# Four transfers of 1024 columns for each unit of a streamed weight

### Which function is being tuned?

```
h   = rmsnorm(x, norm_mix_pre)
a, gate, z, xbc, dt = split(h @ w_in)                     # 2048 x 5136
u   = silu(layernorm(causal_conv31(a * sigmoid(gate))))   # 1024 channels
xs, B, C = split(silu(causal_conv4(xbc)))
y   = ssd_chunked(xs, softplus(dt + bias), -exp(a_log), B, C) + xs * d
y   = grouped_rmsnorm(y * silu(z)) * ssd_norm_w           # 1024 channels
x   = x + rmsnorm(concat[u, y] @ w_out, norm_mix_post)    # 2048 x 2048
h   = rmsnorm(x, norm_ffn_pre)
f   = (silu(h @ w_gate) * (h @ w_up)) @ w_down            # 2048 x 5632, 5632 x 2048
x   = x + rmsnorm(f, norm_ffn_post)
```

### Which lines change?

Each transfer of a unit is cut into transfers of 1024 columns, all on the same queue and the same semaphore; the value that TensorE waits for counts all of them. A unit of 4096 columns has four, one of 3072 three, one of 2048 two, one of 1024 one. A piece reads 4 KB from each row of the unit, at the unit's own stride.

```diff
+PIECE = 1024
...
+        def pieces(n):
+            return stream[n][1] // PIECE
+
+        def landed(n):
+
+            return 16 * sum(pieces(m) for m in range(n % SLOTS, n + 1, SLOTS))
...
             for n, (src, size) in enumerate(stream):
                 if n >= SLOTS:
                     sp.wait_ge(multiplied, n - SLOTS + 1)
-                sp.dma_start(ring[:, n % SLOTS, 0:size], src).then_inc(unit_loaded[n % SLOTS], 16)
+                for at in range(0, size, PIECE):
+                    sp.dma_start(ring[:, n % SLOTS, at:at + PIECE], src[:, at:at + PIECE]).then_inc(unit_loaded[n % SLOTS], 16)
...
-                pe.wait_ge(unit_loaded[n % SLOTS], 16 * (n // SLOTS) + 16)
+                pe.wait_ge(unit_loaded[n % SLOTS], landed(n))
```

### Where does the old version spend its time?

How to read it: one execution, slowest core, us unless ns; L and a number is a source line. 1 busy time by engine, 2 the same in 40 slices (tenths; PEclk the granted TensorE clock), 3 DMA queues, 4 the chain that set the end, 5 groups by cost and what they waited for, 6 DMA issues and landing times.

```text
span 611.2 us, 5545 instructions; the slowest of 8 cores (601.2 to 611.2 us)
## 1 busy us (share of the span) xinstructions
PE 385.5 (63%) x2541; PEld 171.0 (28%) x2541; DVE 63.5 (10%) x117; ACT 54.3 (9%) x107; POOL 5.5 (1%) x26
## 2 busy tenths in 40 slices
PE   2899999999954655546346364654544564545555
PEld 2758667687611101000011010111101221212222
DVE  1241111574301000000000000000000000000001
ACT  4232112211401100000000000000000100000000
POOL 3000000000000000000000000000000000000000
PEclk9999999999986657567776766576777557566658
DMA  8999999999999999999999999999999999999981
GB/s 263 336 338 335 333 341 340 332 340 338 339 339 342 321 341 342 339 345 336 344 337 342 336 341 338 341 335 335 343 343 342 340 342 333 342 336 342 337 287 47
DMA packets 15583, 200.49 MB, mean 328 GB/s; under 512 B 1732, under 2 KB 2244, under 8 KB 2632
## 3 DMA queue, kind: packets, MB, share of 16 engines
q1 hardware_dynamic: 15120, 199.50, 96.5%
q10 hardware_dynamic: 440, 0.64, 0.3%
HBM read 199.87 MB, written 0.26 MB: 327 GB/s over the span
## 4 chain that ended last, share of the span: by engine, by line
DMA 69%; PE 29%; ACT 1%; DVE 1%; issue 0%; DVEq 0%; SPq 0%
DMA ring<-in_w_ffn 36%; DMA ring<-in_w_down 22%; PE ps L766 14%; DMA ring<-in_w_out 5%; PE ps L744 5%; DMA ring<-in_w_end 4%; PE ps L942 3%; PE ps L884 2%; DMA x_rows<-in_x_win 2%; PE ps L821 1%; PE ps L754 1%; PE ps L789 1%; ACT x_t L356 0%; ACT xs_t L345 0%; PE ps L721 0%
## 5 line engine op out<-in xcount | busy, mean ns | idle before, releaser
L942 PE MATMUL ps<-ring,h_t 128*32 128x512 f32 (+1 forms) x768 | 140.2, 873 | 128.4 <-DMA ring<-in_w_ffn 127.6
L884 PE MATMUL ps<-ring,hid_t 128*32 128x256 f32 x704 | 71.8, 575 | 61.7 <-DMA ring<-in_w_down 59.0
L942 PEld LDWEIGHTS ps<-ring,h_t 128*32 128x32 f32 x768 | 26.3, 143 | 239.3 <-DMA ring<-in_w_ffn 188.4
L766 PE MATMUL ps<-x_t,ring 128*128 128x256 f32 x384 | 84.7, 380 | 0.0
L766 PEld LDWEIGHTS ps<-x_t,ring 128*128 128x128 f32 x384 | 72.4, 190 | 12.0 <-issue 2.5
L884 PEld LDWEIGHTS ps<-ring,hid_t 128*32 128x32 f32 x704 | 29.6, 153 | 104.2 <-DMA ring<-in_w_down 56.4
L681 DVE TENSOR_TENSOR hidden<-ps,silu_gate 128x512 f32<-128x512 f32 (+1 forms) x3 | 1.9, 646 | 268.7 <-PE ps L942 268.7
L744 PE MATMUL ps<-ring,x_t 128*64 128x512 f32 x128 | 28.3, 595 | 0.0
L475 ACT ACTIVATE silu_gate<-ps 128x512 f32<-128x512 f32 (+1 forms) x3 | 1.7, 562 | 243.7 <-PE ps L942 243.7
L884 PE MATMUL ps<-ring,y_t 128*32 128x512 f32 x64 | 11.8, 878 | 12.5 <-DMA ring<-in_w_out 12.5
L572 DVE SCALAR_TENSOR_TENSOR xs_t<-x_pad,par,xs_t 128x256 f32<-128x256 f32 x24 | 11.6, 484 | 47.7 <-ACT x_pad L378 47.2
(11 more groups left out here) (149 smaller groups left out, 145.6 us busy)
## 6 DMA issues: line engine op xcount, KB each, us to landing
ring<-in_w_ffn SPq DMA_DIRECT2D x32, 2048.0 KB, 47.2
ring<-in_w_down SPq DMA_DIRECT2D x20, 2048.0 KB, 47.5
ring<-in_w_ffn SPq DMA_DIRECT2D x16, 1536.0 KB, 35.5
ring<-in_w_glu SPq DMA_DIRECT2D x8, 2048.0 KB, 38.1
ring<-in_w_out SPq DMA_DIRECT2D x8, 2048.0 KB, 34.9
ring<-in_w_blocks SPq DMA_DIRECT2D x6, 2048.0 KB, 34.0
ring<-in_w_z SPq DMA_DIRECT2D x4, 2048.0 KB, 29.8
ring<-in_w_c SPq DMA_DIRECT2D x2, 2048.0 KB, 34.2
```

What stands on the lines that cost most here:

```text
L766: last = pe.matmul(ps[:, block_bank(m), 0:WIN], w[:, b, k, :], x_t[:, k, :], start=(k == 0), stop=(k == KC - 1))
L884: last = pe.matmul(tile(bank, j)[:, 0:width], chunk, w[:, i, j, b, :], start=(first and i == 0), stop=(final and i == len(chunks) - 1))
L942: last = pe.matmul(tile(pass_banks(i)[g], j)[:, 0:width], h_t[:, k, :], w[:, q, g, j, :], start=(k == 0), stop=(k == KC - 1))
```

### How long did it take before?

| what | value |
|---|---|
| time, median of 3 runs | 608.82 us (605.8 to 620.16) |
| the profiled execution, span of its slowest core | 611.2 us |
| spans of the 8 cores | 601.2 to 611.2 us |
| PE busy | 385.5 us (63%) |
| DVE, ACT busy | 63.5 us (10%), 54.3 us (9%) |
| DMA moved | 200.49 MB, mean 328 GB/s |
| packets | 15583; under 8 KB: 2632 |
| chain that ended last | DMA 69%, PE 29%, ACT 1%, DVE 1% |

### Did it help?

New time over old: 1.0396, so slower.

The changed kernel takes 630.25 us, median of 4 runs (629.61 to 631.69), against 607.31 us for the kernel before on the same chip (605.76 to 620.16). The ratio is 1.0396, 95% interval 1.0363 to 1.0429: slower by 4.0%, some 23 us. Ratios are of fast executions: one of a kernel that is over 1.5% slower than its fastest, as 620.16 us here and 616.02 us in a later run, is left out.

A forecast was written before the change was run, and what follows sets the result against it. The prediction took the weight stream, with DMA engines full at 340 GB/s, as the bound. Issues stayed hidden and added packets fitted the slack, so it counted 0 to 3 us more: 610 us, range 602 to 626.

The forecast's parts named there:

- The weight stream bounds the kernel, and nothing starts earlier: From 320 to 420 us DMA is always busy at 340 GB/s; the change moves no fewer bytes and starts nothing earlier.
- Four issues stay hidden: On SyncE, four issues cost about 2.1 us of a unit's 6.2 us, hidden behind eight slots of the ring.
- 35200 more packets: On the DMA engines, rows mostly of 16 KB become rows of 4 KB, adding 35200 packets, 2200 for each of 16 engines.
- An engine could do 16 KB in 630 ns, is held to 771 by something shared, and so the three added packets have 141 ns to hide in: In the weight stream, a shared limit leaves each engine 141 ns for each 16 KB, 47 ns for each added packet.
- About 22 ns for a packet, from the landing of a small load: Estimated packet cost: a load of 64-byte rows, 128 packets for each engine, landed some 3 us behind the activations.
- The way to slower (packet cost not overlapped, 48 us): If engines set the rate, 2200 x 22 ns = 48 us come on top, 657 us; slower by over 2%: chance 0.2.

### Why was the prediction wrong?

The change made the kernel slower by 22.9 us, 630.25 against 607.31, where 0 to 3 us were forecast. The main cause: cutting each row of 16 KB into four of 4 KB gives every DMA engine 2200 more packets. By its undisturbed times each adds about 8 ns to its engine, and most of this adds to the time, because the engines are full: their busy share was 0.9 or more in 38 of 40 slices of the span. With one transfer for each unit as before and only the packets shortened to 4 KB, the kernel took 621.73 us against 605.89, 15.8 us more. With pieces contiguous in memory and packets halved again to 2 KB it took 649.42 against 604.87. With four transfers for each unit and packets left at 16 KB it took 603.96 against 604.87. So about 16 of the 23 us are the packets' length, and none that can be measured are the number of transfers. The remaining 7 to 8 us go with the read pattern: with each piece contiguous in memory, everything else as in the change, the kernel took 621.63 us and not 630.25.

- *The weight stream bounds the kernel, and nothing starts earlier.* Right. The DMA share stayed at 1.00 in the stretch 320 to 420 us while TensorE worked about half of it, and no gain came.
- *Four issues stay hidden.* Right in the outcome: four transfers of whole 16 KB rows cost nothing. The 2.1 us for four issues were too few, though: an issue took 1.27 us in the median, up to 4.29, and SyncE came to 40% of the chain that ended last. That share is time in which SyncE waits for room in the queue: in runs with contiguous pieces an issue of 512 KB took 1.27 us in the median and one of 256 KB 0.67, with as many packets in each.
- *35200 more packets.* Right, and 4400 packets of 4 bytes came along, the completions, one for each engine and added transfer. At 9 ns they are 2.5 us of an engine's records.
- *An engine could do 16 KB in 630 ns, is held to 771 by something shared, and so the three added packets have 141 ns to hide in.* This is the step that failed. The 630 was nearly right, an undisturbed packet took 611 ns, but 771 ns is a mean of unlike packets. In the kernel before at least a quarter of the 16 KB packets took no more than 611 ns and were not held at all, the median was 661, and the slowest tenth took 1091 or more. The added packets did not use up the wait: beyond the undisturbed time 16 KB waited 152 to 162 ns on average whether they came as one packet (162, 159 and 152 in three runs), as four of 4 KB (158, 154, 152) or as eight of 2 KB (156). The 25 ns that four packets add to a row came on top.
- *About 22 ns for a packet, from the landing of a small load.* Too large: undisturbed packets of 1 to 16 KB lie on 9 ns plus 37 ns for each KB. The load was misread too: in the trace it came as 128 packets of 1 KB, 8 for each engine and 46 ns each in the median, not as 128 packets of 64 bytes for each engine. Its 3 us behind another load are no price of a packet.
- *The way to slower (packet cost not overlapped, 48 us).* The mechanism happened, the size was off: 2200 x 8.4 ns = 18.4 us in place of 2200 x 22. With the added completions the undisturbed sum is 20.9 us. The 22.9 us that were measured hold the read pattern too, so the two are near each other in part by luck: with the read pattern taken away 15.7 us were left of the 20.9.
- *No term for the read order.* Skipping 12 KB behind each 4 KB was not counted. It was worth 7 to 8 us. This is a term that the sum left out.

The Trainium skill, page "DMA: Bandwidth & Descriptors", section "Why small descriptors are slow (HBM only)", tells of a fixed overhead of about 3 cycles for each packet beside one cycle for each 32 bytes. By that page's figures a packet of 4 KB would lose 3 of 131 cycles, an estimate of 2.3%. The trace agrees in kind and shows more: 9 of 159 ns, 5.7%.

Not settled: what holds the slow packets, and why reading 4 KB out of every 16 costs time; of its 7 to 8 us, 5 were found in longer packets. Nor is it settled what a short queue costs. With packets of 16 KB and only two units issued ahead, four executions took 610.87 to 623.02 us against 605.89, and the profile of the fastest did not show where the others lost their time. A short queue is not the main cause: with packets of 4 KB the kernel took 621.73 us where transfers landed 30.1 us after their issue, and 621.63 where they landed 18.0 after it. Nor did it lower the steady rate in the fastest run with two units ahead: from 320 to 420 us it kept 339 GB/s, where the change has 329. In the changed kernel transfers landed 13.6 us after their issue, and the time outside packets stayed as it was (12.4 us of the span, before 12.7).

### What carries over to other kernels?

When a stream keeps all DMA engines at a share of 1.00, count packets as well as bytes: here the contiguous run of 16, 4 or 2 KB set the packet, and each added packet cost its engine about 8 ns. Cutting a transfer of 2 MB into four cost nothing here when its rows stayed whole and each part still spread over all the partitions. A mean rate below an engine's best is no slack: look at the distribution of packet times before hiding anything in it. When the chain moves to the issuing engine while the DMA share stays at 1.00, ask whether its issues only keep pace with the queue, as they did here.

### What did the runs show of the hardware?

- Where a transfer lands mattered more than its length. Four transfers of 32 neighbouring partitions each ran at 217 GB/s and made the kernel 929.58 us; four of every fourth partition, with the same packets, ran at 339 GB/s and 603.96 us. The Trainium skill, page "SBUF — State Buffer", section "Door 1: The DMA port swizzle (why `[64,N]` ≈ `[32,N]`)", says that DMA bandwidth depends on how many of 16 ports the partitions reach. By its formula 32 neighbours reach 8, and half of its 435 GB/s is an estimate of 217. The two traces agree with that. The reads are not what differs: contiguous pieces of 512 KB that landed on all partitions ran at 329 GB/s, even in packets of 4 KB.
- Transfers of 512 KB in whole rows, with others queued behind them, cost nothing against 2 MB: 339 and 340 GB/s. The Trainium skill, page "DMA: Bandwidth & Descriptors", section "Bandwidth", advises batches of at least 1 MiB for 75% of the peak; its figures are for transfers issued from GpSimd. In this stream, issued from SyncE, the measurement does not bear that out.
- Most packets run undisturbed even with eight cores streaming, and a few wait for long: of the 4 KB packets of the changed kernel at least three quarters took 159 ns or less, one in a hundred over 827 ns, and the mean is 198.6.
- SyncE can be held by its own queue. In the stretch 300 to 440 us an issue of a whole unit of 2 MB took 0.33 us in the kernel before, where SyncE waited for free slots of the ring; with pieces of 1024 columns one of 512 KB took 1.27 us in the median and up to 4.29.
